# A fused layer's front: the first projection tile computed bank by bank beside the step products, modulation weights read in half chunks, running sums copied out in four pieces

## The chip, the cores and the metric

The kernel runs on one core of one Trainium2 chip. The metric is the device time of one execution in microseconds (us); smaller is better. Engines are named as the profile names them: PE (TensorE matmuls), PEld (its weight loads), DVE (VectorE), ACT (ScalarE), POOL (GpSimd), and SP (SyncE), which here only issues DMAs.

## The reference, cut to what matters

One layer over 2048 tokens of width 1024, float32. What the change touches is the beginning:

```python
mod = jax.nn.silu(c) @ w_ada + b_ada                 # 1 x 6144
sh1, sc1, g1, sh2, sc2, g2 = split(mod, 6)
h = layer_norm(x) * (1.0 + sc1) + sh1                # 2048 x 1024
u = h @ w_in                                         # z, xbc, dt_raw, sc_b, sc_c, sc_x, gates
dt = softplus(dt_raw + dt_bias);  la = dt * -exp(a_log)
a_cum = cumsum(la) in each chunk of 64               # the running sums of the scan
```

Behind it come a causal convolution, a chunked scan, an output mix, a mixture of experts and a last layer norm, all unchanged.

## The kernel before, in words

The program is a row of blocks with a barrier of all engines between them: `front` (L233), `decay` (L471), `whole_tiles` (L611) and then the rest. In a block each engine works through its own list in the order of the code, and a `wait_ge` holds everything behind it on that engine. SP's list is the order of the transfers.

**front.** `w_ada` (1024 x 6144) is read in 24 chunks of 128 rows x 2048 columns (1 MB), into a ring of three buffers `mod_w`; `load` (L192) of chunk i waits until chunk i-3 was used. `chunk` (L199) multiplies a chunk by silu(c) on PE: four products with one output row each, in four 32-column strips of the array, into `mod_ps_row`. Chunks 0 to 7 give shift and scale (needed at once), 8 to 15 and 16 to 23 give the four later vectors. After the first eight, a loop goes over 16 tiles t of 128 tokens: DVE takes mean and variance and normalizes (`norm`), PE turns the tile with eight transposes (`turn`, L335) into `nin_ps_t`, ACT scales and shifts it (`modulate`, eight instructions of 128x128) and rounds it to `h_hi`, DVE leaves the rest in `h_lo` (`low`). x comes into a ring of four buffers: `load_x(t)` waits until `turn(t-4)` is done. On PE `turn(t)` is followed, for eight of the first eleven t, by one chunk of the second group, and from t = 6 by `steps`, a quarter of the 24 products of h with the 32 columns `w_dt` for 512 tokens (a bank), six matmuls of 32x512. SP issues, for each t, first the chunk of this t and then the x of t+4.

**decay.** The last step products, 16 transposes, the eight chunks 16 to 23 (five of them only loaded here), and then, when DVE's chain of softplus has left `dec_la`, two products (L520, L521) and 16 small ones (L523) for the running sums; ACT copies them out of PSUM in one instruction (L542), SP stores them to `acum_scratch` and waits for the store.

**whole_tiles.** 56 tiles of the projection, of 96 matmuls 128x512 each (L166; four banks of 24). ACT rounds a tile's weights (`round_w`, L602), DVE takes the rest (`split_w`, L607), and PE waits for that. ACT's list begins with the rounding of tile 0, then works on the sums read back from `acum_scratch`, waits until three parts of them are stored (`parts_out`), and only then rounds tile 1 and drains tile 0 (L694, three DVE instructions L731, L697). Meanwhile POOL fills 17 blocks of `sum_scratch` with zeros, 512 KB each.

Of the kernel before, what the change touches and what calls it, by code (L numbers as in the profile page):

```python
# [23 lines left out]
F32 = mybir.dt.float32  # L24
# [146 lines left out]
class Rows:  # L171

    GROUP = 4
    W = GROUP * BANK
    STRIP = P // GROUP

    def __init__(self, ctx, nc, sem, sems):
        sb, ps = stack(ctx, nc, "mod")
        self.wa = [sb(f"w{i}", [P, self.W]) for i in range(3)]
# [3 lines left out]
        self.psR = [ps(f"row{i}", [P, BANK]) for i in range(2)]  # L183
        self.psH = [ps(f"heads{i}", [P, BANK]) for i in range(2)]
        self.w_in = sems("mod_w", len(self.wa))
# [6 lines left out]
    def load(self, sp, S, A, i):  # L192
        g, k = i // KD, i % KD
        wait(sp, self.chunk_done, i - len(self.wa) + 1)
        apart(sp, S)
        sp.dma_start(self.wa[i % len(self.wa)][:],
                     A["w_ada"][k * P:(k + 1) * P, g * self.W:(g + 1) * self.W]).then_inc(self.w_in[i % len(self.wa)], 16)

    def chunk(self, pe, S, i):  # L199
        g, k = i // KD, i % KD  # L200
        pe.wait_ge(self.w_in[i % len(self.wa)], 16 * (i // len(self.wa) + 1))
        for j in range(self.GROUP):
            last = pe.matmul(self.strip(self.psR[g % 2], j), S.silu_c[:, k:k + 1],
                             self.wa[i % len(self.wa)][:, j * BANK:(j + 1) * BANK], start=k == 0, stop=k == KD - 1)
        last.then_inc(self.chunk_done, 1)

    def add(self, dve, g):
        dve.wait_ge(self.chunk_done, (g + 1) * KD)
        dve.tensor_tensor(self.bias[g - 1][:], self.psR[g % 2][:], self.bias[g - 1][:], ALU.add).then_inc(self.row_added, 1)
# [10 lines left out]

def steps_of(pe, M, h_hi, h_lo, cols, ks=range(KD)):

    b = cols.start // BANK
    out = M.psH[b % 2][0:HEADS, cols.start - b * BANK:cols.stop - b * BANK]
# [7 lines left out]
def front(nc, A, S, sem, sems, M, h_hi, h_lo):  # L232


    with ExitStack() as ctx:
# [5 lines left out]
        NWA = len(M.wa)  # L241
        STRIP = P // GROUP
        assert W == 2 * D and NG == 3
        cT = sb("cT", [P, KD])
# [7 lines left out]
        kept = sb("kept", [P, BANK])  # L252
        b_up = M.heads[:, FF:2 * FF]
        psT = [ps(f"t{i}", [P, KD, P]) for i in range(2)]
        psC = M.psH[1][:, 0:BANK // P * GROUP].rearrange("p (m j) -> p m j", j=GROUP)
# [8 lines left out]
        def chunks_with(t):  # L264

            return [KD + i for i in range(KD) if i * 3 // 2 == t]

        with nc.Block() as block:
            @block.sync
            def _(sp):  # L270
                def load_w(i):
                    M.load(sp, S, A, i)

                def load_x(t):
                    wait(sp, transposed, t - R + 1)
# [3 lines left out]
                for i in range(KD):  # L279
# [3 lines left out]
                    if i == KD - 2:  # L283
                        load_x(0)
# [4 lines left out]
                sp.dma_start(S.dt_alog, A["a_log"][0].partition_broadcast(P)).then_inc(S.dt_in, 16)  # L289
                for t in range(TT):  # L290
                    for i in chunks_with(t):
                        load_w(i)
                    if t + R < TT:
                        load_x(t + R)
                for i in range(2 * KD, 2 * KD + NWA):
                    load_w(i)

            @block.gpsimd
            def _(pool):
# [8 lines left out]
                for part in M.bias:  # L308
                    pool.memset(part[:], 0.0).then_inc(bias_zero, 1)
                pool.wait_ge(bias_zero, 2)  # L310
                pool.wait_ge(M.chunk_done, KD)
                pool.dma_start(b_up, A["b_gu"][:, FF:2 * FF]).then_inc(bgu_in, 16)
                for g in range(1, NG):
                    for j in range(GROUP):
# [19 lines left out]
            def _(pe):  # L334
                def turn(t):  # L335
                    pe.wait_ge(normed, t + 1)
                    wait(pe, modulated, t - 1)
                    for k in range(KD):
                        last = pe.transpose(psT[t % 2][:, k, :], xt[t % R][:, k * P:(k + 1) * P], S.ident[:])
                    last.then_inc(transposed, 1)  # L340
                def steps(b, quarter):
                    if quarter == 0:
                        pe.wait_ge(dt_split, 1)
                        pe.wait_ge(split, 4 * (b + 1))
                        if b == 2:
                            pe.wait_ge(M.heads_kept, 1)
                    last = steps_of(pe, M, h_hi, h_lo, slice(b * BANK, (b + 1) * BANK), range(2 * quarter, 2 * quarter + 2))
# [4 lines left out]
                for part in M.psR:  # L352
                    pe.matmul(part[:], kept[:, 0:P], kept[:], start=True, stop=True)
                pe.wait_ge(silu_done, 1)
                for i in range(KD):
                    M.chunk(pe, S, i)
# [4 lines left out]
                for t in range(TT):  # L361
                    turn(t)
                    for i in chunks_with(t):
                        M.chunk(pe, S, i)
# [6 lines left out]
                pe.wait_ge(M.heads_kept, 2)  # L371
# [3 lines left out]
            def _(act):  # L375
# [4 lines left out]
                def modulate(t):  # L380
                    half = t % 2
# [2137 lines left out]
```

## Time and profile before

| | us |
|---|---|
| time, median of 3 runs | 6039.75 (6035.91 to 6048.47) |
| span of the profiled execution | 6038.1 |
| front (start to 112.17) | 112.2 |
| decay (to the first instruction of whole_tiles, 145.84) | 33.7 |
| whole_tiles, start to the first matmul of tile 3 (216.15) | 70.3 |

The profiled execution is shown by its span, from its first to its last instruction; it lies 1.65 us under the median of the runs, and a sum made against the span is moved up by that much. Over the whole span PE is busy 96%; in the first of the page's 40 slices, where the front and most of decay lie, 6 tenths.

### The profile page before, as it was taken

What the parts mean: (1) busy time and instruction counts of PE and PEld (TensorE: products, weight loads), DVE (VectorE), ACT (ScalarE), POOL (GpSimd) and SP (SyncE); (2) the same over time, 40 slices, a digit from 0 to 9 for tenths busy, and PEclk for the clock granted to TensorE, in tenths of its full rate; (3) what the DMA queues carried; (4) which work ended last, traced back from release to release, by engine and by line L of the source; (5) the groups of instructions that cost most, each with busy time, mean ns of one, the idle gap of its engine ahead of it and who ended that gap; (6) DMA issues with size and microseconds to landing.
All of it is one profiled execution on the core that took longest, in us unless ns stands there. A gap on an engine that the chain in (4) does not pass through costs nothing. (4 is left out here: it accounts for less than half of the span.)

```text
span 6038.1 us, 78550 instructions
## 1 busy us (share of the span) xinstructions
PE 5794.2 (96%) x27606; PEld 4706.1 (78%) x27606; DVE 4246.3 (70%) x3395; ACT 3136.3 (52%) x2857; POOL 1029.8 (17%) x746
## 2 busy tenths in 40 slices
PE   6999999998999989999969999999999999999997
PEld 2888888886777768887748888888888888888884
DVE  4333200224566665555779999999999999999996
ACT  5222111003444444442347777777777777777772
POOL 1000000002333320002501111111111111111113
PEclk7999999999999999999979999999999999999998
DMA  6321121113444455554338543316468359622365
GB/s 238 130 73 72 74 73 66 46 48 113 134 138 130 139 162 189 183 183 155 126 154 338 198 149 122 122 28 215 151 218 323 122 210 405 227 90 59 117 217 191
DMA packets 298556, 924.58 MB, mean 153 GB/s; under 512 B 25808, under 2 KB 163280, under 8 KB 260368
## 3 DMA queue, kind: packets, MB, share of 16 engines
q1 hardware_dynamic: 207696, 701.59, 31.7%
q0 software_dynamic: 40800, 170.84, 10.1%
q10 hardware_dynamic: 49920, 50.34, 2.4%
q8 instruction: 80, 1.31, 0.1%
q14 instruction: 60, 0.49, 0.0%
HBM read 744.27 MB, written 178.54 MB: 153 GB/s over the span
## 5 line engine op out<-in xcount | busy, mean ns | idle before, releaser
L2104 DVE TENSOR_TENSOR moe_w_lo<-keep_w_gu,moe_w_hi 128x2048 fp32r<-128x2048 f32 x648 | 1441.0, 2287 | 3.4 <-ACT moe_w_hi L2050 3.4
L2050 ACT CAST moe_w_hi<-keep_w_gu 128x2048 fp32r<-128x2048 f32 x648 | 1241.6, 1917 | 375.4 <-PE moe_ps_gu L1993 190.5
L2110 DVE TENSOR_TENSOR moe_w_lo<-moe_w_dn,moe_w_hi 128x2048 fp32r<-128x2048 f32 x324 | 734.3, 2288 | 31.7 <-ACT moe_w_hi L2060 31.7
L2060 ACT CAST moe_w_hi<-moe_w_dn 128x2048 fp32r<-128x2048 f32 x324 | 621.5, 1919 | 254.9 <-PE moe_ps_gu L1993 254.9
L1993 PE MATMUL moe_ps_gu<-moe_w_hi,moe_hT_hi 128*128 128x512 f32 x2592 | 702.9, 393 | 12.3 <-DVE moe_w_lo L2104 12.3
L166 PE MATMUL prj_ps_p<-h_hi,prj_w_hi 128*128 128x512 f32 x1792 | 698.3, 390 | 7.4 <-DVE prj_w_lo L607 7.4
L166 PE MATMUL prj_ps_p<-h_hi,prj_w_lo 128*128 128x512 f32 x1792 | 698.1, 390 | 0.0
L166 PE MATMUL prj_ps_p<-h_lo,prj_w_hi 128*128 128x512 f32 x1792 | 698.0, 390 | 0.0
L1993 PE MATMUL moe_ps_gu<-moe_w_lo,moe_hT_hi 128*128 128x512 f32 x2592 | 694.2, 390 | 0.0
L1993 PE MATMUL moe_ps_gu<-moe_w_hi,moe_hT_lo 128*128 128x512 f32 x2592 | 694.2, 390 | 0.0
L1993 PEld LDWEIGHTS moe_ps_gu<-moe_w_lo,moe_hT_hi 128*128 128x128 f32 x2592 | 487.6, 188 | 101.9
L1993 PEld LDWEIGHTS moe_ps_gu<-moe_w_hi,moe_hT_hi 128*128 128x128 f32 x2592 | 481.9, 188 | 108.7 <-issue 12.9
L1993 PEld LDWEIGHTS moe_ps_gu<-moe_w_hi,moe_hT_lo 128*128 128x128 f32 x2592 | 487.1, 188 | 101.4
L607 DVE TENSOR_TENSOR prj_w_lo<-h_w_in,prj_w_hi 128x1024 fp32r<-128x1024 f32 x80 | 97.7, 1221 | 530.0 <-ACT prj_w_hi L602 527.7
L2022 PE MATMUL moe_ps_down<-moe_w_hi,moe_aT_hi 128*128 128x512 f32 x1296 | 407.5, 396 | 2.6 <-DVE moe_aT_lo L2138 2.6
L2022 PE MATMUL moe_ps_down<-moe_w_lo,moe_aT_hi 128*128 128x512 f32 x1296 | 400.0, 390 | 0.0
L2022 PE MATMUL moe_ps_down<-moe_w_hi,moe_aT_lo 128*128 128x512 f32 x1296 | 399.4, 389 | 0.0
L166 PEld LDWEIGHTS prj_ps_p<-h_hi,prj_w_hi 128*128 128x128 f32 x1792 | 337.0, 188 | 77.7 <-DVE prj_w_lo L607 7.6
L166 PEld LDWEIGHTS prj_ps_p<-h_lo,prj_w_hi 128*128 128x128 f32 x1792 | 337.0, 188 | 70.0
L166 PEld LDWEIGHTS prj_ps_p<-h_hi,prj_w_lo 128*128 128x128 f32 x1792 | 336.9, 188 | 70.1
L731 DVE SCALAR_TENSOR_TENSOR prj_out<-prj_ps_p,prj_conv_w,prj_out 128x2047 f32<-128x2047 f32 (+2 forms) x72 | 169.1, 2349 | 246.2 <-ACT prj_out L694 239.6
L1032 ACT ACTIVATE ssd_m<-ssd_ps_acum,table_acum 128x128 f32<-128x128 f32 x512 | 139.7, 383 | 355.1 <-PE ssd_ps_s L1002 329.9
(325 smaller groups left out, 9528.1 us busy)
## 6 DMA issues: line engine op xcount, KB each, us to landing
keep_w_gu<-in_w_gu_t SPq DMA_DIRECT2D x128, 2048.0 KB, 9.1
moe_w_dn<-in_w_down_t SPq DMA_DIRECT2D x64, 2048.0 KB, 10.1
rows_scratch<-prj_out POOLq DMA_DIRECT2D x48, 1024.0 KB, 4.4
brn_w<-in_w_branch_t SPq DMA_DIRECT2D x64, 768.0 KB, 6.6
h_w_in<-in_w_in_t SPq DMA_DIRECT2D x80, 512.0 KB, 4.3
moe_b_gu<-b_gu_scratch SPq DMA_DIRECT2D x32, 1024.0 KB
mod_w<-in_w_ada SPq DMA_DIRECT2D x24, 1024.0 KB, 6.9
rows_scratch<-ssd_out ACTq DMA_DIRECT2D x96, 256.0 KB, 2.9
```

What stands on the lines that cost most here:

```text
L166: last = pe.matmul(out, lhs[a](k), rhs[b](k), start=(k == 0 and n == 0), stop=(k == steps - 1 and n == 2))
L607: dve.tensor_tensor(w_lo[s][:], w[:], w_hi[s][:].bitcast(F32), ALU.subtract).then_inc(w_split, 1)
L731: ins = dve.scalar_tensor_tensor(out=ob[s][:, shift:], in0=psP[s][:, :SEQ - shift], scalar=cw[:, bass.ds(i * CONV + CONV - 1 - shift, 1)], ...
L1032: last = act.activation(m[s][:, h, :], psA[:, h, :], ACT.Relu, scale=-1.0, bias=S.acum[:, col:col + 1])
L1993: last = pe.matmul(psG[:, c * BANK:(c + 1) * BANK], x[:, u, :], w[u % NB][:, c * BANK:(c + 1) * BANK], start=(u == 0 and m == 0), stop=(u ...
L2022: last = pe.matmul(psD[:, c * BANK:(c + 1) * BANK], x[:, k, :], w[b][:, j * D + c * BANK:j * D + (c + 1) * BANK], start=(k == 0 and m == 0 ...
L2050: act.copy(w_hi[n % NB][:], raw(w_gu, n)).then_inc(gu_hi, 1)
L2060: act.copy(w_hi[(GU + n) % NB][:], raw(w_dn, n)).then_inc(dn_hi, 1)
L2104: dve.tensor_tensor(w_lo[n % NB][:], raw(w_gu, n), w_hi[n % NB][:].bitcast(F32), ALU.subtract).then_inc(gu_lo, 1)
L2110: dve.tensor_tensor(w_lo[b][:], raw(w_dn, n), w_hi[b][:].bitcast(F32), ALU.subtract).then_inc(dn_lo, 1)
```

## The change

Three parts. In the front, `w_ada` is read in 48 half chunks of 128 x 1024 (512 KB) into a ring of four buffers, all of them in the front; each tile t takes two half chunks, and x's transfer comes ahead of them on SP. `turn` and `modulate` go in two halves of four transposes, each half with a PSUM tile of its own that is no longer doubled. The first projection tile's weights are read, rounded and split in the front, and its product is made there, `project_bank` behind each quarter of `steps` (banks 0 to 2), with the first half of bank 3 in decay and the second half in whole_tiles. In decay, the running sums go through two PSUM banks in four pieces. In whole_tiles, tile 1's weights are the first transfer, and the first rounding.

```diff
 class Rows:
+    HALF = W // 2
+    PARTS = 2 * KD
-        self.wa = [sb(f"w{i}", [P, self.W]) for i in range(3)]
...
+def project_bank(pe, S, w_hi, w_lo, h_hi, h_lo, b, ks=range(KD)):
+    cols = slice(b * BANK, (b + 1) * BANK)
+    for k in ks:
+        for n, (w, h) in enumerate(((w_hi, h_hi), (w_hi, h_lo), (w_lo, h_hi))):
+            last = pe.matmul(S.psP0[:, cols], w[:, k, :], h[:, k, cols], start=(k == 0 and n == 0), stop=(k == KD - 1 and n == 2))
+    return last
...
 def front(nc, A, S, sem, sems, M, h_hi, h_lo):
-            return [KD + i for i in range(KD) if i * 3 // 2 == t]
+            return range(PARTS + 2 * t, PARTS + 2 * t + 2)
...
                 def load_w(i):
-                    M.load(sp, S, A, i)
+                    g, k, half = i // PARTS, i // 2 % KD, i % 2
+                    wait(sp, M.chunk_done, i - NWA + 1)
...
                 def load_x(t):
-                    wait(sp, transposed, t - R + 1)
+                    wait(sp, transposed, 2 * (t - R + 1))
...
+                sp.dma_start(S.prj_w[:], A["w_in_t"][0:P, :].rearrange("p (k m) -> p k m", k=KD)).then_inc(S.prj_in, 16)
                 for t in range(TT):
+                    if t + R < TT:
+                        load_x(t + R)
                     for i in chunks_with(t):
                         load_w(i)
-                    if t + R < TT:
-                        load_x(t + R)
-                for i in range(2 * KD, 2 * KD + NWA):
-                    load_w(i)
...
+                def chunk(i):
+                    pe.wait_ge(w_in[i % NWA], 16 * (i // NWA + 1))
+                    if i == 2 * PARTS:
+                        pe.wait_ge(M.row_added, 1)
+                    for j in range(2):
+                        last = pe.matmul(M.strip(M.psR, 2 * half + j), S.silu_c[:, k:k + 1], wa[i % NWA][:, j * BANK:(j + 1) * BANK],
...
                 def turn(t):
                     pe.wait_ge(normed, t + 1)
+                    for half in range(2):
+                        wait(pe, modulated, 2 * t + half - 1)
...
                 def steps(b, quarter):
+                    ks = range(2 * quarter, 2 * quarter + 2)
...
+                    project_bank(pe, S, S.w_hi0, S.w_lo0, h_hi, h_lo, b, ks)
...
                     for b in range(2):
-                        if t == 4 * b + 12:
+                        if t == 4 * b + 10:
                             keep_heads(b)
...
 def decay(nc, A, S, sem, sems, M, h_hi, h_lo):
-                sp.dma_start(S.prj_w[:], A["w_in_t"][0:P, :].rearrange("p (k m) -> p k m", k=KD)).then_inc(S.prj_in, 16)
-                for i in range(2 * KD + len(M.wa), 3 * KD):
-                    M.load(sp, S, A, i)
-                sp.wait_ge(copied, 1)
+                sp.wait_ge(copied, 4)
...
-                for i in range(2 * KD, 3 * KD):
-                    M.chunk(pe, S, i)
+                project_bank(pe, S, S.w_hi0, S.w_lo0, h_hi, h_lo, 3, range(4))
...
+                for b in range(4):
+                    wait(pe, copied, b - 1)
+                    for t in range(4 * b, 4 * b + 4):
+                        last = pe.matmul(psAT[b % 2][0:HEADS, t % 4 * P:(t % 4 + 1) * P], la[:, t * HEADS:(t + 1) * HEADS], S.tri[:],
...
+                for b in range(4):
+                    act.wait_ge(turned, b + 1)
+                    act.copy(acT[:, b * BANK:(b + 1) * BANK], psAT[b % 2][0:HEADS, :]).then_inc(copied, 1)
...
 def whole_tiles(nc, A, S, sem, sems, h_hi, h_lo, w_hi, w_lo, gb, params, w_split, done, load_w, round_w, split_w):
-                apart(sp, S)
+                load_w(sp, 1)
...
-                load_w(sp, 1)
...
+                    if isinstance(q, int) and n == 0:
+                        project_bank(pe, S, w_hi[0], w_lo[0], h_hi, h_lo, 3, range(4, KD)).then_inc(done, 1)
+                        return
...
-                round_w(act, 0, 0)
+                round_w(act, 1, 1)
```

SP's list at the start of the tile loop of the front, before (`nin_transposed` counts turned tiles, `mod_chunk` used chunks; the first row is the chunk of t = 0, the second the x of t = 4 into the first of four buffers):

```order
L196 DMA mod_w2<-in_w_ada 128x2048 [waits mod_chunk]
L277 DMA nin_x0<-in_x 128x1024 [waits nin_transposed]
L196 DMA mod_w0<-in_w_ada 128x2048 [waits mod_chunk]
L277 DMA nin_x1<-in_x 128x1024 [waits nin_transposed]
L277 DMA nin_x2<-in_x 128x1024 [waits nin_transposed]
L196 DMA mod_w1<-in_w_ada 128x2048 [waits mod_chunk]
```

and SP's list at the same place in the changed kernel, for t = 0 and 1 (`nin_w` are the half chunks):

```order
L280 DMA nin_x0<-in_x 128x1024 [waits nin_transposed]
L275 DMA nin_w0<-in_w_ada 128x1024 [waits mod_chunk]
L275 DMA nin_w1<-in_w_ada 128x1024 [waits mod_chunk]
L280 DMA nin_x1<-in_x 128x1024 [waits nin_transposed]
L275 DMA nin_w2<-in_w_ada 128x1024 [waits mod_chunk]
L275 DMA nin_w3<-in_w_ada 128x1024 [waits mod_chunk]
```

The chunk of a tile stood ahead of the x that waits for this tile's turn; its two half chunks now stand behind it, for t = 0 to 11. For t = 12 to 15 there is no x left to load.

PE's list at t = 6, before (L339 is the turn, L203 the chunk, L227 a quarter of the step products):

```order
L339 MATMUL nin_ps_t0<-keep_ident,nin_x2 128x128 [waits nin_modulated,nin_normed]
L339 MATMUL nin_ps_t0<-keep_ident,nin_x2 128x128 x7
L203 MATMUL mod_ps_row1<-mod_w0,table_silu_c 1x512 [waits mod_w0]
L203 MATMUL mod_ps_row1<-mod_w0,table_silu_c 1x512 x3
L227 MATMUL mod_ps_heads0<-h_hi,mod_dt_hi 32x512 [waits nin_split,nin_dt_split]
L227 MATMUL mod_ps_heads0<-h_lo,mod_dt_hi 32x512
```

and PE's list at t = 6 in the changed kernel (L357 turn, L347 half chunks, L212 step products, L222 the projection), from the second half of the turn to the next turn:

```order
L357 MATMUL nin_ps_t1<-keep_ident,nin_x2 128x128 x3
L347 MATMUL mod_ps_row<-nin_w0,table_silu_c 1x512 [waits nin_w0]
L347 MATMUL mod_ps_row<-nin_w0,table_silu_c 1x512
L347 MATMUL mod_ps_row<-nin_w1,table_silu_c 1x512 [waits nin_w1]
L347 MATMUL mod_ps_row<-nin_w1,table_silu_c 1x512
L212 MATMUL mod_ps_heads<-h_hi,mod_dt_hi 32x512 [waits nin_split,prj_w_split,nin_dt_split]
...
L222 MATMUL prj_ps_p0<-h_hi,h_w_hi0 128x512
L222 MATMUL prj_ps_p0<-h_lo,h_w_hi0 128x512
...
L357 MATMUL nin_ps_t0<-keep_ident,nin_x3 128x128 [waits nin_modulated,nin_normed]
```

Behind each turn PE now waits for two landings, and six matmuls 128x512 are added to each quarter of the step products, ahead of the next turn.

## Rows read from the trace of the kernel before

**Rows 1.** Busy time by stretch; x counts instructions, then PE's granted clock, DMA share, GB/s.

```profile
0.00:32.20 32.20, 18.35 (x77) 3.84 (x77) 4.94 (x13) 3.37 (x5) 5.87 (x17) 0.71 0.86 344
32.20:112.17 79.97, 57.02 (x288) 30.25 (x288) 53.19 (x90) 66.65 (x162) 10.72 (x13) 0.77 0.60 224
112.17:145.84 33.67, 19.94 (x141) 8.15 (x140) 12.25 (x15) 9.01 (x10) 1.95 (x4) 0.81 0.49 180
145.84:216.15 70.31, 67.94 (x288) 55.97 (x289) 23.55 (x12) 17.04 (x11) 10.98 (x20) 0.94 0.57 203
```

**Rows 2.** Who waited for whom, first 150 us: total us, times, longest.

```profile
PE mod_ps_row L203 <- DMA mod_w<-in_w_ada: 36.0, 18, 5.7
```

**Rows 3.** Timeline of SP in the front: start, length; one refill of x and chunk.

```profile
44.90 0.33 SPq L277 DMA_DIRECT2D nin_x<-in_x  x1
56.76 0.33 SPq L277 DMA_DIRECT2D nin_x<-in_x  x1
57.20 0.37 SPq L196 DMA_DIRECT2D mod_w<-in_w_ada  x1
```

**Rows 4.** Timeline of PE in the front, tiles 3 to 6.

```profile
50.88 1.89 PE L203 MATMUL mod_ps_row<-mod_w,table_silu_c 128*1 128x512 f32 x8 [5.21 <-DMA mod_w<-in_w_ada]
52.70 1.97 PE L339 MATMUL nin_ps_t<-keep_ident,nin_x 128*128 128x128 f32 x8
54.60 1.04 PE L203 MATMUL mod_ps_row<-mod_w,table_silu_c 128*1 128x512 f32 x8
55.57 1.09 PE L339 MATMUL nin_ps_t<-keep_ident,nin_x 128*128 128x128 f32 x8
62.95 1.89 PE L203 MATMUL mod_ps_row<-mod_w,table_silu_c 128*1 128x512 f32 x8 [4.13 <-DMA mod_w<-in_w_ada]
```

**Rows 5.** DMA issues, stretch 85 to 90 us: KB each, us to landing.

```profile
nin_x<-in_x SPq DMA_DIRECT2D x2, 512.0 KB, 3.5
```

**Rows 6.** Timeline of PE, projection: two neighbours early in tile 0; first matmuls of tiles 1, 2, 3.

```profile
148.81 0.63 PE L166 MATMUL prj_ps_p<-h_lo,prj_w_hi 128*128 128x512 f32 x1
149.23 0.63 PE L166 MATMUL prj_ps_p<-h_hi,prj_w_lo 128*128 128x512 f32 x1
172.63 0.39 PE L166 MATMUL prj_ps_p<-h_hi,prj_w_hi 128*128 128x512 f32 x1
194.39 0.39 PE L166 MATMUL prj_ps_p<-h_hi,prj_w_hi 128*128 128x512 f32 x1
216.15 0.39 PE L166 MATMUL prj_ps_p<-h_hi,prj_w_hi 128*128 128x512 f32 x1
```

**Rows 7.** Timeline of PE at the front's end: first and last of 24.

```profile
107.83 0.36 PE L227 MATMUL mod_ps_heads<-h_hi,mod_dt_hi 128*32 128x384 f32 x1
111.84 0.34 PE L227 MATMUL mod_ps_heads<-h_hi,mod_dt_lo 128*32 128x384 f32 x1
```

**Rows 8.** Timeline of ACT in the front: a copy of step products, a tile's modulation.

```profile
89.90 0.57 ACT L395 COPY mod_heads<-mod_ps_heads 32x512 f32<-32x512 f32 x1
90.57 2.84 ACT L385 ACTIVATE nin_h<-nin_ps_t,table_modT 128x128 f32<-128x128 f32 x8
```

**Rows 9.** Timeline of decay, from the end of DVE's chain to the store.

```profile
126.04 0.69 DVE L566 SCALAR_TENSOR_TENSOR dec_la<-table_dt,dec_a 128x512 f32<-128x512 f32 x1
134.06 2.08 PE L520 MATMUL mod_ps_heads<-dec_la,keep_tri 128*128 128x512 f32 x2
137.18 3.68 PE L523 MATMUL dec_ps_acumT<-keep_tri,dec_la 128*32 128x128 f32 x32
140.90 1.86 ACT L542 COPY mod_heads<-dec_ps_acumT 32x2048 f32<-32x2048 f32 x1 [1.53 <-PE dec_ps_acumT L523]
142.84 0.34 SPq L507 DMA_DIRECT2D acum_scratch<-mod_heads  x1
```

**Rows 10.** Timeline of ACT and DVE at the projection's start.

```profile
145.86 1.05 ACT L602 CAST prj_w_hi<-h_w_in 128x1024 fp32r<-128x1024 f32 x1 [3.10 <-PEq L498]
170.00 1.05 ACT L602 CAST prj_w_hi<-h_w_in 128x1024 fp32r<-128x1024 f32 x1 [11.84 <-DMA parts_scratch<-prj_out]
172.83 2.07 ACT L694 ACTIVATE prj_out<-prj_ps_p,prj_conv_b,prj_conv_w 128x2048 f32<-128x2048 f32 x1 [1.79 <-PE prj_ps_p L166]
184.97 1.23 DVE L607 TENSOR_TENSOR prj_w_lo<-h_w_in,prj_w_hi 128x1024 fp32r<-128x1024 f32 x1 [2.92 <-ACT prj_w_hi L602]
```

**Rows 11.** DMA issues, stretch 112 to 114 us: a weight tile, nothing beside it.

```profile
h_w_in<-in_w_in_t SPq DMA_DIRECT2D x1, 512.0 KB, 3.7
```

More of the change, by code:

```diff
@@ L190, in strip @@
         return t[j * self.STRIP:j * self.STRIP + 1, :]
-    def load(self, sp, S, A, i):
-        g, k = i // KD, i % KD
-        wait(sp, self.chunk_done, i - len(self.wa) + 1)
-        apart(sp, S)
[L196 to L205, printed above, removed]
     def add(self, dve, g):
-        dve.wait_ge(self.chunk_done, (g + 1) * KD)
-        dve.tensor_tensor(self.bias[g - 1][:], self.psR[g % 2][:], self.bias[g - 1][:], ALU.add).then_inc(self.row_added, 1)
+        dve.wait_ge(self.chunk_done, (g + 1) * self.PARTS)
+        dve.tensor_tensor(self.bias[g - 1][:], self.psR[:], self.bias[g - 1][:], ALU.add).then_inc(self.row_added, 1)
     def store(self, pool, S, g):
@@ L240, in front @@
         NG = 6 * D // W
-        NWA = len(M.wa)
+        NWA = 4
         STRIP = P // GROUP
+        PARTS = M.PARTS
         assert W == 2 * D and NG == 3
+        wa = [sb(f"w{i}", [P, M.HALF]) for i in range(NWA)]
+        w_in = sems("nin_w", NWA)
         cT = sb("cT", [P, KD])
@@ L334, in _ @@
             def _(pe):
+                def chunk(i):
+                    g, k, half = i // PARTS, i // 2 % KD, i % 2
+                    pe.wait_ge(w_in[i % NWA], 16 * (i // NWA + 1))
+                    if i == PARTS:
+                        pe.wait_ge(first_kept, 1)
+                    if i == 2 * PARTS:
+                        pe.wait_ge(M.row_added, 1)
+                    for j in range(2):
+                        last = pe.matmul(M.strip(M.psR, 2 * half + j), S.silu_c[:, k:k + 1], wa[i % NWA][:, j * BANK:(j + 1) * BANK],
+                                         start=k == 0, stop=k == KD - 1)
+                    last.then_inc(M.chunk_done, 1)
                 def turn(t):
                     pe.wait_ge(normed, t + 1)
[L337 to L340, printed above, removed]
+                    for half in range(2):
+                        wait(pe, modulated, 2 * t + half - 1)
+                        for k in range(KH):
+                            m = half * KH + k
+                            last = pe.transpose(psT[half][:, k, :], xt[t % R][:, m * P:(m + 1) * P], S.ident[:])
+                        last.then_inc(transposed, 1)
                 def steps(b, quarter):
@@ L343, in steps @@
                         pe.wait_ge(dt_split, 1)
+                        pe.wait_ge(S.w_split, 1)
                         pe.wait_ge(split, 4 * (b + 1))
-                        if b == 2:
-                            pe.wait_ge(M.heads_kept, 1)
-                    last = steps_of(pe, M, h_hi, h_lo, slice(b * BANK, (b + 1) * BANK), range(2 * quarter, 2 * quarter + 2))
+                        wait(pe, M.heads_kept, b)
+                    ks = range(2 * quarter, 2 * quarter + 2)
+                    last = steps_of(pe, M, h_hi, h_lo, slice(b * BANK, (b + 1) * BANK), ks)
                     if quarter == 3:
                         last.then_inc(M.heads_done, 1)
+                    project_bank(pe, S, S.w_hi0, S.w_lo0, h_hi, h_lo, b, ks)
                 pe.wait_ge(consts, 5)
-                for part in M.psR:
-                    pe.matmul(part[:], kept[:, 0:P], kept[:], start=True, stop=True)
+                pe.matmul(M.psR[:], kept[:, 0:P], kept[:], start=True, stop=True)
                 pe.wait_ge(silu_done, 1)
-                for i in range(KD):
-                    M.chunk(pe, S, i)
+                for i in range(PARTS):
+                    chunk(i)
                 pe.wait_ge(first_kept, 1)
@@ L686, in ahead @@
                 def ahead(n, s):
-                    round_w(act, n + 1, 1 - s)
+                    if not (isinstance(n, int) and n == 0):
+                        round_w(act, n + 1, 1 - s)
                     act.wait_ge(done, n + 1)
@@ L723, in ahead @@
                 def ahead(n, s):
-                    split_w(dve, n + 1, 1 - s)
+                    if not (isinstance(n, int) and n == 0):
+                        split_w(dve, n + 1, 1 - s)
                 def xbc(n, i, s):
```

110 lines of the change are left out of this document (61 added, 49 removed).

## The prediction, on record before the result

> **What bounds the kernel now.** I read the busy time by stretch first. From tile 3 of the projection on, PE is busy nearly all the time and nothing of this change is left, so what the change is worth is decided in the first 216.15 us [rows 1]: there PE is busy for 67.94 of 70.31 us in the projection, but for 18.35 of 32.20 and 57.02 of 79.97 in the front and 19.94 of 33.67 in decay, and ACT and DVE are not full there either. The front moves 344 GB/s in its first 32.20 us and 224 GB/s behind that, with a DMA share of 0.60: it is not limited by transfers as such, but by who waits for which. The chain that ended last is no help, it covers the end of the program only. The list of waits says it: PE stood 36.0 us for chunks of modulation weights, 18 times [rows 2]. The timeline shows one such wait. SP sends the x of a later tile as soon as a turn is done, and a chunk behind it; the x at 44.90 and at 56.76, the chunk 0.44 us later; PE starts on these chunks at 50.88 and 62.95, 5.98 and 6.19 us after the x [rows 3, 4]. In between PE does nothing: the turn of the next tile stands behind the chunk in its list. So 1.5 MB behind a turn cost 6.1 us from issue to use, and what the front pays is how many tiles pay that in full. Before, only eight chunks stand in the tile loop, and each is issued behind the turn of the tile before its own.
>
> **The change: the front.** SP's list in the changed kernel has, for t = 0 to 11, the x of tile t+4, which waits for turn(t), and behind it the two half chunks that PE wants right behind turn(t). SP takes its list in order, so these half chunks cannot leave before turn(t) has ended; PE takes its list in order, so turn(t+1) cannot start before they are used. Each of twelve tiles therefore pays one full round trip, and neither the ring of four nor the smaller transfers can shorten it. The bytes of a tile are as in the waits above, 0.5 MB of x and two halves of 1 MB, so the trip is 6.1 us, and 0.1 us for SP to notice the end of the turn (turn at 55.57 for 1.09 us, x at 56.76 [rows 3, 4]): 6.2.
>
> Then the PE work of a tile. A chunk after such a wait took 1.89 us, one without a wait ahead of it 1.04; a turn 1.97 and 1.09 [rows 4]: after an idle stretch of 5.21 us PE runs at the lower of its two levels (1.2 GHz), and is back at the higher (2.4 GHz) some matmuls later. The half chunks stand in two strips each instead of four, so each half runs for as long as a whole chunk; their first lands some 1.3 us ahead of the second (x alone takes 3.5 us and x with 1 MB 6.1 [rows 3 to 5], so half a MB adds 1.3), so about one chunk time lies behind the second landing: 1.89. A matmul of 512 columns goes every 0.42 us at the lower level and every (194.39 - 172.63) / 96 = 0.227 at the higher [rows 6].
>
> - Tiles 0 to 5: 6.2 + 1.89 + 1.5 for the turn (between its two rows, since PE has then worked for 3 us) = 9.6 each, 57.6.
> - Tiles 6 to 11: 6.2 + 1.89 + 12 matmuls, two of them still slow (0.84 + 2.27 = 3.1), + a turn at 1.1 = 12.3 each, 73.8. Once in this stretch ACT copies the step products (0.57) ahead of the modulation of the tile that PE's next turn must wait for (half of 2.84, twice [rows 8]); 1.4 us of it lie beside the last six matmuls. I take 2.0. Together 75.8.
> - Tiles 12 to 15 have no x ahead, their half chunks leave two tiles early: 1.1 + 1.04 + 2.7 = 4.8 each, and such a copy once more: 21.2.
> - Behind the loop: 24 matmuls instead of 12, 5.4; the 24 of 384 columns as before, from 107.83 to the end at 112.17, 4.3 [rows 1, 7].
>
> The front up to the first turn carries the same bytes through the same pipe: 32.2, unchanged [rows 1]. Sum: 32.2 + 57.6 + 75.8 + 21.2 + 5.4 + 4.3 = 196.5, where it was 112.2: **+84.3**. ACT's modulation and rounding of a tile (2.84, and 1.05 for a cast of 128x1024 [rows 8, 10]) and DVE's work lie inside the waits. The 84 matmuls of tile 0 made early are counted: 72 in the tiles, 12 in decay. Rounding and splitting its weights (1.05 and 1.23 [rows 10]) lies in the same waits, of an early tile; without that cover it would be 2.3. Bounds: every turn, chunk and matmul at the higher level gives 8.3 and 11.0 a tile, 16 less; all at the lower 10.1 and 15.3, 21 more.
>
> Where a page bears on it: the Trainium skill, "DMA: Bandwidth & Descriptors", Rules for kernel authors, wants 1 MiB or more in a DMA and a wait placed late behind an early issue. The first would make halves slower; in the rows above a 0.5 MB x and a 1 MB chunk sent together need 6.1 us, not 3.5 and more one after the other, so latency is paid once, and the first rule costs nothing here; the second is what twelve tiles go against. The page's fit for one DMA (section Anatomy of one DMA, stated for GpSimd's path: 2.0 us and bytes over 436 GB/s) would, as an estimate, make three in a row 9.6 us and the sum 41 us larger.
>
> **Decay.** DVE's chain ends at 126.04 + 0.69 = 126.73; PE starts on it at 134.06, since chunks 16 to 23 stand ahead [rows 9]. They are gone; the 12 matmuls put there take 2.7 us beside DVE's chain. Gain 7.3. The running sums: one copy of 1.86 behind all matmuls becomes four of 0.57 [rows 8], three beside matmuls: 1.2 less. The store and the barrier behind it stay. **-8.5**; if the pieces wait for one another, -7.
>
> **Projection.** Tile 1 started at 172.63, 26.8 us into the block, behind all of tile 0; of that 12 matmuls are left, 5 us at the lower level. Tile 1's weights, now first in the list, need 3.7 us [rows 11], 1.05 and 1.23 [rows 10]: tile 1 starts 6 us into the block and ends at 29 to 30. But tile 2 wants weights that ACT rounds only after it has drained tile 0, and ACT still waits for the stored parts, which landed at 170.00, 24.2 us into the block [rows 10], beside POOL's zeros, which have not moved. From ACT's drain at 172.83 to the end of the split at 186.20 it is 13.4 us [rows 10]. So tile 2 starts at 24.2 + 13.4 = 37.6, PE having idled for 8 us, and with ten matmuls at the lower level (2.0) ends at 37.6 + 2.0 + 21.8 = 61.4, where it ended at 70.3 [rows 1, 6]: **-8.9**. A wait has taken the place of half the gain; without it -18, with the stores 5 us later -4.
>
> Sum: 84.3 - 8.5 - 8.9 = +66.9 on a span of 6038.1, 6105.0, and 1.65 for the median of the runs: **6107**.
>
> **The rivals.**
> 1. *The forecast:* the twelve round trips decide, 6088 to 6128 by the bounds above. 0.81.
> 2. *The same, but PE at the lower level throughout, and trips of 7 us* where POOL's and SP's transfers meet: +21 and +10, 6138. For it: each wait of over 4 us shown was followed by a slow chunk [rows 4]. Against it: a chunk at 54.60 is fast again after 3.7 us of work. Beyond 6128: 0.07.
> 3. *Each transfer pays its own latency:* three of 3.5 us one behind the other, 10.5 instead of 6.1, 12 times: +53, 6160. It is what the 1 MiB rule of the Trainium skill's DMA page would mean. Against it stand 5.98 and 6.19. 0.03.
> 4. *No difference:* the half chunks do get ahead of the turns (PE's turn is not the last thing SP waits for), then a tile takes what its engines need: about 4 (ACT) for six tiles, 1.1 + 2.1 + 2.7 = 5.9 (PE) for ten, with the copies 87: front 32.2 + 87 + 9.7 = 129, +17, which decay and projection give back: 6039. 0.05.
> 5. *Faster:* the matmuls moved into the front fall into waits that PE has there anyway (57.02 of 79.97 busy [rows 1]), and the front grows by less than 5 us, so that -17.4 of decay and projection remain in the main: 6023 to 6027. The point is 5 us over 16 tiles, 0.3 a tile; a single exposed trip of 6 us ends it. 0.04.
>
> **How the numbers follow.** Case 1 is the predicted time. Its bounds, narrowed since not all tiles will lie at one end, and the projection's -18 to -4, give 6088 to 6128; outside lie 0.07, 0.03, 0.05 and 0.04. A difference under 0.2% (12 us) cannot be told from none here. Slower 0.91, same 0.05, faster 0.04.
>
> **What would show it.** Right: PE waiting about 4.9 us for the first half chunk behind each of the turns 0 to 11, and not behind 12 to 15; SP's x issued 0.1 us behind every turn; the front at 190 to 205 us and decay at 25; PE idle some 8 us ahead of the third projection tile. Wrong: half chunks that have landed when a turn ends, or a front under 130 us; then the order on SP is not what holds PE, and the first step above fails.

## The result, and the profile after

The changed kernel takes 6128.39 us (median of 4 runs, 6125.28 to 6129.29) against 6040.39 (4 runs, 6035.91 to 6048.47): a ratio of 1.0143, interval 1.0131 to 1.0156, slower by 88 us. 6107 was forecast, with a range of 6088 to 6128; the median lies at the upper end of it, 0.4 us past. The sign holds and so does the mechanism of the front; the projection's share of the forecast does not, and the sum is 21 us short. The profiled execution has a span of 6127.7 us.

Busy time by stretch, of the changed kernel, cut at the first turn, the end of the front, the end of decay and the first matmul of the fourth projection tile, columns as in [rows 1]:

```profile
0.00:35.67 35.67, 21.55 (x75) 2.98 (x75) 4.83 (x13) 3.36 (x5) 4.87 (x15) 0.94 0.86 306
35.67:206.87 171.20, 106.33 (x424) 46.63 (x424) 54.66 (x91) 68.51 (x163) 10.76 (x14) 0.73 0.40 139
206.87:232.85 25.98, 13.48 (x88) 9.45 (x89) 12.24 (x15) 9.35 (x13) 1.98 (x5) 0.80 0.05 11
232.85:302.98 70.13, 52.25 (x205) 42.15 (x205) 22.33 (x11) 15.86 (x10) 10.91 (x20) 0.83 0.58 204
```

Against [rows 1] the front has grown by 94.7 us (206.87 for 112.17), decay has shrunk by 7.7, and the projection's stretch is as long as before (70.13 for 70.31) with 15.7 us less work for PE in it. In the front DMA has fallen from 224 to 139 GB/s: there is more to move and it moves more slowly, so something is waiting to be sent.

PE and SP of the changed kernel around tile 1, timeline (L357 the turn, L347 the half chunks, L280 x, L275 the half chunks' transfers):

```profile
46.33 1.97 PE L357 MATMUL nin_ps_t<-keep_ident,nin_x 128*128 128x128 f32 x8
53.25 3.12 PE L347 MATMUL mod_ps_row<-nin_w,table_silu_c 128*1 128x512 f32 x8 [4.95 <-DMA nin_w<-in_w_ada]
56.30 1.97 PE L357 MATMUL nin_ps_t<-keep_ident,nin_x 128*128 128x128 f32 x8
48.39 0.33 SPq L280 DMA_DIRECT2D nin_x<-in_x  x1
48.83 0.84 SPq L275 DMA_DIRECT2D nin_w<-in_w_ada  x2
```

The turn ends at 48.30, SP sends x at 48.39, PE stands for 4.95 us and starts the next turn at 56.30, 8.0 us behind the end of the last (7.9 to 8.7 in the twelve tiles, 8.2 on average). The list of waits for 35.67 to 206.87 (total, times, longest) has this twelve times, once for each of the turns 0 to 11:

```profile
PE mod_ps_row L347 <- DMA nin_w<-in_w_ada: 61.7, 12, 5.5
```

ACT at the projection's start, timeline, and the first matmul of the third tile and of the fourth:

```profile
244.59 1.91 ACT L742 CAST prj_cx<-prj_c 32x2048 fp32r<-32x2048 f32 x1 [6.04 <-DMA prj_c<-acum_scratch]
265.22 2.06 ACT L724 ACTIVATE prj_out<-prj_ps_p,prj_conv_b,prj_conv_w 128x2048 f32<-128x2048 f32 x1 [14.40 <-DMA parts_scratch<-prj_out]
276.27 1.03 ACT L628 CAST h_w_hi<-h_w_in 128x1024 fp32r<-128x1024 f32 x1
278.70 0.79 PE L166 MATMUL prj_ps_p<-h_hi,h_w_hi 128*128 128x512 f32 x1 [15.36 <-DVE h_w_lo L633]
302.98 0.39 PE L166 MATMUL prj_ps_p<-h_hi,prj_w_hi 128*128 128x512 f32 x1
```

The block starts at 232.85. The stored parts have landed when ACT goes on at 265.22, 32.4 us into it, where it was 24.2 [rows 10]; the third tile starts at 45.9 us instead of the forecast 37.6, behind 15.4 us of idle PE instead of 8.

### The profile page after: what moved, and what is told of

The parts are those of the page before. It is cut to its first block and busy times, and to the rows that moved or that the text cites. A ratio compares the mean times of both kernels' runs of the same rounds, so it can differ in the third digit from the quotient of the medians.

```text
span 6127.7 us, 78601 instructions
## 1 busy us (share of the span) xinstructions
PE 5822.6 (95%) x27604; PEld 4707.4 (77%) x27604; DVE 4250.3 (69%) x3395; ACT 3131.9 (51%) x2860; POOL 1031.5 (17%) x745
## 5 line engine op out<-in xcount | busy, mean ns | idle before, releaser
L166 PE MATMUL prj_ps_p<-h_hi,h_w_hi 128*128 128x512 f32 x864 | 337.2, 390 | 15.4 <-DVE h_w_lo L633 15.4
L166 PE MATMUL prj_ps_p<-h_hi,prj_w_hi 128*128 128x512 f32 x896 | 349.4, 390 | 2.5 <-DVE prj_w_lo L633 2.5
L166 PE MATMUL prj_ps_p<-h_lo,prj_w_hi 128*128 128x512 f32 x896 | 349.0, 390 | 0.0
L166 PE MATMUL prj_ps_p<-h_hi,prj_w_lo 128*128 128x512 f32 x896 | 349.0, 390 | 0.0
L166 PE MATMUL prj_ps_p<-h_lo,h_w_hi 128*128 128x512 f32 x864 | 337.1, 390 | 0.0
L166 PE MATMUL prj_ps_p<-h_hi,h_w_lo 128*128 128x512 f32 x864 | 337.0, 390 | 0.0
L1997 POOL COPY moe_home_i<-keep_slot_home 128x1 int32 (+1 forms) x81 | 138.3, 1707 | 952.0 <-ACT moe_rows L2106 952.0
```

The costliest lines, as they stand in the source:

```text
L166: last = pe.matmul(out, lhs[a](k), rhs[b](k), start=(k == 0 and n == 0), stop=(k == steps - 1 and n == 2))
L1997: pool.tensor_copy(home_i[:], S.slot_home[:, bass.ds(i, 1)]).then_inc(homed, 1)
```

## The experiments

Times of runs are medians; spans and stretches are of the one profiled execution of each.

**1. Weights ahead of x.** SP's loop in the front:

```diff
-                    if t + R < TT:
-                        load_x(t + R)
                     for i in chunks_with(t):
                         load_w(i)
+                    if t + R < TT:
+                        load_x(t + R)
```

> The changed kernel with one edit: in SP's tile loop of the front, the two half chunks of tile t stand ahead of the x of tile t+4 again. The same bytes, the same PE work, the same ring. Theory A (the round trip behind each turn is what the front pays): the half chunks of a tile leave one turn earlier, so the trip of 6 us lies beside the chunk, the products and the next turn; PE's waits of 5.1 us behind turns 0 to 11 shrink to 2 us or less, tiles 0 to 5 take 4.5 to 6.5 us instead of 10.2, tiles 6 to 11 take 6 to 8 instead of 13.2, the front ends at 125 to 145 instead of 206.9, the kernel takes 6045 to 6068. Rival B (it is PE's own work: the added matmuls and the lower clock): the tiles keep 9 us and more, the front ends above 190, 6110 to 6128. Rival C (twelve tiles are limited by the rate of the transfers, 1.5 MB in 6 us, whatever the order): tiles 0 to 11 all take 6 us or more even where PE has less work than that, the front ends at 145 to 160, 6068 to 6083.

6060.33 us, 68 less than the changed kernel, by moving two lines; 63 of them lie in the front. Stretches from the first turn to tile 6, and to tile 12, and PE's waits for half chunks from 36 to 144 us:

```profile
36.09:71.05 34.96, 24.07 (x97) 8.30 (x97) 23.34 (x42) 24.65 (x61) 8.88 (x10) 0.72 0.76 280
71.05:110.25 39.20, 32.03 (x170) 16.63 (x169) 23.11 (x39) 26.43 (x64) 2.40 (x4) 1.00 0.75 269
PE mod_ps_row L347 <- DMA nin_w<-in_w_ada: 16.0, 12, 4.1
```

5.8 us for each of tiles 0 to 5 and 6.5 for 6 to 11, where it was 10.2 and 13.2; the front ends at 143.65. A holds and B falls: PE does the same work. But A expected waits of 2 us or less, and tiles 0, 2, 4, 6 and 8 still wait 2.3 to 4.1 us, so C was not yet excluded for tiles 0 to 5.

**2. Weights two places ahead**, with the half chunks of tile t+1 ahead of x(t+4), and those of tile 0 ahead of the loop, behind x(1):

```diff
+                load_x(1)
+                for i in chunks_with(0):
+                    load_w(i)
...
+                    if t + 1 < TT:
+                        for i in chunks_with(t + 1):
+                            load_w(i)
                     if t + R < TT:
                         load_x(t + R)
-                    for i in chunks_with(t):
-                        load_w(i)
```

> The changed kernel with SP's tile loop in the front reordered once more: the two half chunks of tile t+1 stand ahead of the x of tile t+4 (those of tile 0 ahead of the loop), so that no half chunk stands behind a turn of its own or the neighbouring tile; the ring stays at four. With the half chunks ahead of x by one place only, PE still waited 2.3 to 4.1 us before every second tile. Theory A (a trip is hidden if it can begin early enough): those waits go too, tiles 0 to 5 take 4.4 to 5.2 us each (1.5 MB at 306 to 344 GB/s) instead of 5.8, tiles 6 to 11 6.0 to 6.4, the front ends at 126 to 138 instead of 143.7, 6040 to 6055. Rival J (four buffers are two tiles' halves, refilled only when used: one trip in two tiles stays whatever the order): waits of 2 us or more before every second tile, the front at 140 to 146, 6056 to 6063.

6045.57 us (1.0008 of the kernel before, interval 0.9999 to 1.0017); the front ends at 126.79, 80 us earlier. The same two stretches, and what PE waited for from 34.66 to 126.79:

```profile
34.66:63.72 29.06, 22.40 (x97) 8.19 (x97) 20.92 (x37) 23.41 (x58) 8.33 (x10) 0.72 0.90 336
63.72:96.06 32.34, 29.99 (x169) 16.41 (x169) 23.95 (x43) 27.13 (x67) 2.39 (x4) 1.00 0.93 326
PE nin_ps_t L361 <- ACT nin_h L409: 6.8, 10, 1.1
PE mod_ps_row L351 <- DMA nin_w<-in_w_ada: 3.7, 3, 1.9
```

4.8 and 5.4 us a tile: A, and against J and C. The same bytes move at 336 GB/s, at a DMA share of 0.90 and 0.93, so the transfers are nearly full; but PE waits for a half chunk only three times, in the first six tiles, and in tiles 6 to 11 it is busy for 29.99 of 32.34 us. In the tile loop the ring of four was no limit.

**3. The same order in the kernel before**, x put ahead of its whole chunk there (the first edit's reverse):

> The kernel before with one edit: in SP's tile loop of the front the x of tile t+4 stands ahead of the chunk of tile t, as in the changed kernel. Everything else (whole chunks, ring of three, nothing of the projection in the front) is that of before. Theory A (the order alone exposes a trip for each chunk that stands behind its own turn): each of the eight tiles with a chunk pays some 5 us of waiting, 40 in all, where the loop's chunks cost 18.5 before, the front ends 15 to 30 us later at 127 to 142, 6055 to 6070. Rival T (whole chunks and a ring of three are refilled late anyway, so the order costs nothing here): the front within 5 us of 112, 6035 to 6046.

6080.95 us, 1.0063 (1.0048 to 1.0079). Stretches to the first turn, and from there to the end of the front:

```profile
0.00:35.55 35.55, 19.89 (x77) 3.83 (x77) 4.93 (x13) 3.37 (x5) 5.86 (x17) 0.70 0.81 304
35.55:152.44 116.89, 60.38 (x288) 30.85 (x288) 52.80 (x90) 66.81 (x162) 10.93 (x13) 0.70 0.42 156
```

A's direction, beyond its range: the front ends 40.3 us later than before, not 15 to 30, and 36.9 of them lie in the loop. PE now waits 6.0 to 8.2 us eight times instead of the 5 that I took from the half chunks; a whole chunk can be started on only when all of it has landed. The order alone slows both kernels. And the first turn stands at 35.55 where it was at 32.20, with the first eight chunks' code untouched: so that stretch differs by 3 us between two kernels with the same ring. In this trace PE started the first chunk 0.4 us later and took 1.88 us for it instead of 1.19, and the first refill of the ring, which waits for that chunk, left at 8.85 us instead of 7.77; why the clock stood lower there no run shows.

**4. The first 16 half chunks without the ring**, into a place of their own (`h_lo`'s, not yet in use):

```diff
+        def buffer(i):
+            g, k, half = i // PARTS, i // 2 % KD, i % 2
+            if g == 0:
+                return S.stage[:, k, half * M.HALF:(half + 1) * M.HALF]
+            return wa[i % NWA][:]
...
-                    wait(sp, M.chunk_done, i - NWA + 1)
+                    if g > 0:
+                        wait(sp, M.chunk_done, i - NWA + 1)
```

> The changed kernel with the first 16 half chunks going to a place of their own (where h_lo will stand later), so that SP sends them without waiting for the ring of four; the ring serves the other 32 as before. Theory H (the ring of 2 MB, where it was 3 MB, keeps fewer bytes under way): the last of the 16 lands at 25 to 27 us instead of 30.9, the first turn starts at 29 to 33 instead of 35.7, and all behind it is as much earlier: 6122 to 6126. Rival I (half chunks as such move slower than whole ones): the last lands at 29 us or later and the first turn stays at 35 or more, 6126 to 6130.

One run, 6119.37 us: 9 less than the changed kernel, where H had 2 to 6. The first turn stands at 32.09, 3.6 us earlier, and the front ends at 201.09:

```profile
0.00:32.09 32.09, 17.90 (x75) 3.17 (x75) 4.94 (x13) 3.37 (x5) 5.39 (x16) 0.84 0.90 350
```

H by its marks, and against I: sent without a wait, half chunks move at 350 GB/s, as whole ones did at 344 [rows 1]. Four kernels without the ring for them (4, 9, 10 and 11) have the first turn at 31.5 to 32.1, seven with the ring of four at 34.7 to 36.1. What is left of the 9 us lies outside the stretch that the edit touches.

**5. The early products later**, the 72 of banks 0 to 2 made in whole_tiles:

```diff
 def steps(b, quarter):
-                    project_bank(pe, S, S.w_hi0, S.w_lo0, h_hi, h_lo, b, ks)
...
 def tile(q, s):
+                        for b in range(3):
+                            project_bank(pe, S, w_hi[0], w_lo[0], h_hi, h_lo, b)
```

> The changed kernel with the 72 early products of tile 0 (banks 0 to 2) taken out of the front and made in whole_tiles, ahead of the second half of bank 3. Theory A (each tile of the front is a chain of trip, chunk, products and turn, so products add to it): tiles 6 to 11 become 1.5 us shorter each, tiles 12 to 15 some 1.4, the end 2.7, the front ends some 17 us earlier at 190; in whole_tiles tile 1 starts some 16 us later than 7.0 us into the block, but tile 2 is held by the stored parts until 45.9 us into it anyway, so the block loses 0 to 2; in all 6112. Rival D (the early products lie in waits that PE has in the front anyway, the fifth case of the prediction): the front stays at 206.9 and whole_tiles loses 0 to 2, 6128 to 6130.

6108.36 us, 20 less than the changed kernel. The front ends at 193.74, 13.1 earlier (A, a little less than the 17): the products lay on the chain. The surprise is whole_tiles, which got shorter too:

```profile
220.05:284.35 64.30, 64.30 (x276) 52.95 (x277) 22.33 (x11) 15.98 (x10) 10.93 (x20) 0.97 0.63 222
```

PE is busy for the whole 64.30 us: 72 products more, and the fourth tile 5.8 us earlier in the block than in the changed kernel. (The five kernels that leave this block as it is, the changed one and numbers 1, 2, 4 and 8, took 66.2 to 70.1 us for it, so the gain is at least 1.9.) The products fill the time in which the third tile's weights wait for the stored parts. So in the changed kernel the early products bought nothing where they were taken away and cost 13 us where they were put.

**6. The zeros later**, POOL's fill behind the first tile's output:

```diff
                 pool.wait_ge(zeroed, 1)
+                pool.wait_ge(act_out, 1)
                 for t in range(TT + 1):
```

> The changed kernel with POOL's zero fill of 17 x 512 KB in whole_tiles held until ACT has finished the output of the first tile. Theory E (the zeros delay the sums' read-back, the three stores of parts and the weights of tile 2): the sums land some 6.5 us into the block instead of 11.7, the last part some 18 instead of 32.3, the third tile starts at about 31 instead of 45.9 us into the block, PE waits 1 to 2 us ahead of it instead of 15.4, the fourth tile starts at 55 to 57 instead of 70.1; 6112 to 6116. Rival F (the read-back and the stores take that long by themselves, and SP's own issue times): third tile at 43 us or later, 6126 to 6129. Rival G (the zeros only move the delay: they then meet the weights and stores of the next tiles): third tile at 31, but a wait of 5 us or more ahead of the fourth or fifth, 6120 to 6128. The front is unchanged.

6111.5 us, 17 less. The start of whole_tiles:

```profile
231.60:284.37 52.77, 49.92 (x205) 40.44 (x206) 22.33 (x11) 15.96 (x10) 10.89 (x20) 0.94 0.59 203
```

E, with a little more than its gain: the third tile starts 30.9 us into the block behind 0.7 us of idle PE, the fourth at 52.8, 13 us or more below the 66.2 to 70.1 of number 5, and no later one waits. Transfers of this run, 231.5 to 248 us, and of the changed kernel, 232 to 256 (KB each, median us to landing):

```profile
parts_scratch<-prj_out SPq DMA_DIRECT2D x2, 256.0 KB, 2.6
prj_c<-acum_scratch SPq DMA_DIRECT2D x1, 256.0 KB, 3.3
```
```profile
sum_scratch<-prj_zero POOLq DMA_DIRECT2D x17, 512.0 KB, 11.8
parts_scratch<-prj_out SPq DMA_DIRECT2D x2, 256.0 KB, 10.2
prj_c<-acum_scratch SPq DMA_DIRECT2D x1, 256.0 KB, 8.5
```

A store of 256 KB takes 2.6 us alone and 10.2 beside POOL's fill. The Trainium skill, "DMA: Bandwidth & Descriptors", Rules for kernel authors, says that DMAs issued from different engines run on the same 16 DMA engines and interleave; these rows agree.

**7. The sums first on SP**, the zeros left where they are:

```diff
+                sp.dma_start(sums, S.acum_d).then_inc(sums_in, 16)
                 load_w(sp, 1)
...
-                sp.dma_start(sums, S.acum_d).then_inc(sums_in, 16)
```

> The changed kernel with one edit: in whole_tiles the read-back of the sums is SP's first transfer, ahead of tile 1's weights and the four small parameters (it was sixth, 3.3 us into the block); POOL's zeros stay where they are. Theory P (the place on SP is what made the stored parts late): the sums land 3 to 6 us into the block instead of 11.7, the last part at 24 to 27 instead of 32.3, the third tile starts at 37 to 41 instead of 45.9, the fourth at 61 to 66 instead of 70.1, 6118 to 6124. Rival Q (beside the zeros every store takes 7 us and more, wherever it stands): the last part at 29 or later, third tile at 42.5 or later, 6124 to 6129.

6118.52 us, and P at every mark: the block starts at 232.08, the read-back takes 4.2 us, the third tile starts at 272.05 (40.0 us into the block), the fourth at 295.82 (63.7).

```profile
232.08:295.82 63.74, 52.94 (x205) 42.60 (x205) 22.32 (x11) 15.74 (x10) 10.90 (x20) 0.87 0.63 224
prj_c<-acum_scratch SPq DMA_DIRECT2D x1, 256.0 KB, 4.2
parts_scratch<-prj_out SPq DMA_DIRECT2D x2, 256.0 KB, 8.1
```

Q falls by its marks, though its premise is seen: beside the zeros the stores still take 8.1 us. In the five kernels with the read-back in its old place it took 6.4 to 8.9 us, and the third tile started at 41.7 to 45.9; 4.2 and 40.0 lie outside of both.

**8. Work put into the waits:**

```diff
                     turn(t)
+                    if 6 <= t < 12:
+                        for k in range(10):
+                            pe.matmul(S.psP0[:, 3 * BANK:SEQ], S.w_hi0[:, k % KD, :], h_hi[:, k % KD, 0:BANK], start=True, stop=True)
```

> The changed kernel with work added that nothing uses: in tiles 6 to 11, between the turn and the wait for the first half chunk, PE makes ten more matmuls 128x512 into a bank that is free then. They need 2.3 to 4.2 us and the wait is 4.9 to 5.4, so they end ahead of the landing. Theory N (the lower clock behind each wait costs time, because PE stood still): the granted clock in tiles 6 to 11 rises, the first matmuls behind the wait go at 0.23 instead of 0.42 us, chunk and products get 1.5 to 2.5 us shorter in each of six tiles, the front ends 9 to 15 us earlier, 6113 to 6119. Rival O (the clock is not set by what PE did just before): chunk and products as long as before, 6126 to 6130, or later by what the ten overrun.

6116.19 us: inside N's range, but by luck. Tiles 6 to 11, in this run and in the changed kernel:

```profile
95.85:171.31 75.46, 55.76 (x231) 29.20 (x230) 21.55 (x37) 25.25 (x61) 2.39 (x4) 0.90 0.43 153
```
```profile
96.90:176.12 79.22, 46.98 (x170) 19.25 (x169) 21.55 (x37) 25.29 (x61) 2.39 (x4) 0.72 0.41 146
```

The granted clock rises from 0.72 to 0.90, the unused matmuls counted in, and the six tiles are 3.8 us shorter, 0.6 each and not 1.5 to 2.5. The ten end ahead of the landing, PE stands for 2.7 to 3.1 us more, and in tiles 6, 8 and 11 the second half chunk and the first four or five matmuls behind it still run at the lower level. The other 8 us of the 12 are not shown to come from it: the front as a whole is 4.8 shorter, and 3.9 lie in the start of whole_tiles, which is untouched here.

**9. The three together** (edits 2, 4 and 6):

> The changed kernel with three edits together: half chunks of tile t+1 ahead of the x of tile t+4, the first 16 half chunks without the ring, the zero fill of whole_tiles held until the first tile's output is finished. If the three places found so far are all that the change loses, they add up: first turn at 32, the front ends at 120 to 134, decay takes 26, the fourth tile of the projection starts 53 to 55 us into whole_tiles, so at 199 to 215 where the kernel before had 216.15, 6022 to 6040. Rival K (each of them only moves a transfer into another's way: with SP and POOL both sending early, the read-back or the weights of later tiles get slower): fourth tile after 216, 6040 to 6055.

6025.34 us, 0.9974 of the kernel before (0.9964 to 0.9984): faster than both. First turn at 31.91, front to 122.10, fourth tile at 201.68, 14.5 us ahead of [rows 6]:

```profile
147.82:201.68 53.86, 50.81 (x204) 41.18 (x205) 22.33 (x11) 15.96 (x10) 10.89 (x20) 0.91 0.58 198
```

The gains nearly add up, 103 us where the three alone had 83, 9 (of one run) and 17; K falls.

**10. The three together, with the early products later:**

> The kernel with the three edits together, and the 72 early products of tile 0 made in whole_tiles instead of the front. In whole_tiles this costs some 11.5 us (fourth tile at 64.3 instead of 52.8 us into the block, as the two single runs had it). Theory L (once no trip is exposed, PE is what the front waits for from tile 6 on): the front gets shorter by 13 to 17 us, 2 to 6 us less than with the early products. Theory M (transfers set the front's pace, and the early products lie beside them): the front gets shorter by 8 us or less, 4 to 11 us more than with the early products.

6032.33 us (0.9983, 0.9974 to 0.9992). M by its numbers: the front gets 4.8 us shorter (117.27), whole_tiles 10.4 longer (64.26 for 53.86). That it is the transfers which then set the front's pace is not shown. Once the trips are hidden, the early products are worth 7 us: they lengthen the front by less than half of what they save in whole_tiles.

**11. Three more on top of 9**: the sums first, tile 1's weights loaded in decay, seven eighths of bank 3 in decay:

> The kernel with the three edits together (half chunks ahead, first 16 without the ring, zeros later) and three more: the sums' read-back first on SP in whole_tiles, tile 1's weights loaded in decay already, and seven eighths of bank 3 instead of half in decay's wait for DVE. If the start of whole_tiles is limited by tile 1's weights and then by the stored parts, tile 1 starts 2.5 to 4 us into the block instead of 7.4, the third tile at 26 to 30 instead of 32.0, the fourth at 49 to 52 instead of 53.9, decay unchanged at 26: 2 to 5 us less than with the three edits alone, 6018 to 6024. Rival S (PE must wait for the stored parts all the same, now ahead of the third tile): third tile at 31 or later with a wait ahead of it, 6024 to 6028.

6023.01 us, 0.997 (0.9959 to 0.9981), the fastest kernel here, 2 us below number 9, with intervals that overlap. Tile 1 starts 2.3 us into the block instead of 7.4, the third tile at 28.3 behind 1.7 us of idle PE, the fourth at 50.2; S, which had the third tile at 31 or later, falls.

## Why the prediction was right, and where it was short

**Right: the first step.** The half chunks behind an x that waits for the turn expose one trip in each of twelve tiles. Shown by 1 and 2 (two orders, the same work, 68 and 83 us) and by 3 in the other kernel. From the end of a turn to the end of its chunks 8.2 us were measured on average, 6.2 + 1.89 = 8.09 forecast. Rival 3 falls with it, which had 10.5 for the trip alone. So does rival 2, in the main: trips of 7 us were not seen (8.2 less the chunk's 1.89 is 6.3), and PE was at the lower level in the turns and chunks of tiles 0 to 5, but not throughout in 6 to 11. So does rival 4: the half chunks did not get ahead of the turns. With the order put right (number 2) the front took 126.8 us, where rival 4 had 129; its terms were not right one by one (1.04 us for two half chunks that have landed, not 2.1; 4.8 for an early tile, not 4). Tiles 12 to 15 and what is left of the front took 30.75 us, forecast 21.2 + 5.4 + 4.3 = 30.9. Rival 5 falls by number 5: the products did not fall into waits.

**Short by 3.6 and 3.4: tiles 0 to 5 and 6 to 11** (61.2 for 57.6, 79.2 for 75.8). The turn's "1.5, between its two rows" was 1.97 in tiles 0 to 5, 2.8 of the 3.6: PE was still at the lower level after each wait (granted clock 0.61 over these tiles). In tiles 6 to 11 it was not two of twelve matmuls that went 0.43 us apart but none to six, tile by tile, 2.6 of the 3.4.

**Short by 3.5: "the front up to the first turn: 32.2, unchanged".** It was 35.7. Number 4 shows that waiting for the ring of four buffers costs this much. Whether the ring of three whole chunks costs it as well stays open: that one had 32.20 once and 35.55 once.

**Right within 0.8: decay.** -7.7, forecast -8.5. The 7.3 for the chunks came, of the 1.2 for the pieces only 0.3. From the first product to the store's issue it is 8.50 us (221.31 to 229.81) against 8.78 [rows 9]. Products and copies of the changed kernel:

```profile
221.31 2.07 PE L540 MATMUL dec_ps_a<-dec_la,keep_tri 128*128 128x512 f32 x2 [8.45 <-DVE dec_la L592]
223.18 1.91 PE L541 MATMUL dec_ps_e<-dec_la,keep_ones 128*128 128x512 f32 x2
225.02 1.44 PE L546 MATMUL mod_ps_heads<-keep_tri,dec_la 128*32 128x128 f32 x8
229.12 0.57 ACT L564 COPY mod_heads<-mod_ps_row 32x512 f32<-32x512 f32 x1 [0.30 <-PE mod_ps_row L546]
```

The small products and copies end 0.9 us sooner, but PE has stood for 8.45 us and makes the two large products in 3.7 us, where it took 3.1 coming straight from the chunks.

**Failed: the projection's -8.9**; it was -0.2. The step said that the stored parts land 24.2 us into the block beside zeros "which have not moved". The zeros had not, the read-back of the sums had. Before (SP's issue, and transfers from 145.5 to 162 us), and SP's issue in the changed kernel:

```profile
147.72 0.44 SPq L658 DMA_DIRECT2D prj_c<-acum_scratch  x1
prj_c<-acum_scratch SPq DMA_DIRECT2D x1, 256.0 KB, 4.2
parts_scratch<-prj_out SPq DMA_DIRECT2D x2, 256.0 KB, 8.9
```
```profile
236.10 1.18 SPq L685 DMA_DIRECT2D prj_c<-acum_scratch  x1
```

Tile 1's weights and the parameters stand ahead of it; it was issued 3.3 instead of 1.9 us into the block and took 8.5 instead of 4.2. ACT had the sums 5.6 us later, and the stores behind them added 2.6 (10.2 us for one where it was 8.9). The rest of the step held: with 32.4 in the place of 24.2 its own sum has the third tile at 45.8 and the fourth at 69.6, where 45.9 and 70.1 were measured. Number 7 undoes the order alone and gives the third tile at 40.0, within 2.4 us of the forecast 37.6, and a gain of 6.6; number 6 removes the zeros themselves and gives 17.5, near the -18 named for a start without that wait. The prediction's own bound, "with the stores 5 us later -4", named the direction and stopped short: they came 8 us later.

Behind the fourth tile the changed kernel takes 2.8 us longer (5824.7 for 5821.9 us) in code that is the same; nothing here explains that, and runs of one kernel differ by more.

**Luck: the range.** The errors that count all have the same sign. The upper bound was made from PE at the lower level in all twelve tiles, and of the 22.7 us by which the span missed only some 6 are of that kind; the ring's 3.5 were in none of its terms, and of the projection's 8.7 its term for late stores had 4.9. That the time still lies at its edge is luck. (The bound itself is 20 above the sum and not 21: 6.2 + 1.89 + 5.04 + 1.97 is 15.1 a tile, not 15.3.) The front, too, ended at 206.87, past the 190 to 205 that were to show it.

## What to carry to other kernels

On a queue that is served in order, a transfer that waits for the present step must not stand ahead of one that this step's successor needs; order them by when each can be sent. Here that was worth 68 and 83 us, and the depth of the ring 3.5. Before crediting work moved into an earlier stage, look at what the stage it leaves will wait for next, and what the stage it enters has on its chain. A chain of small round trips is the one to protect from a bulk fill that nobody waits for: hold the fill back.

## What the runs showed that I had not expected

- Unused work put into PE's waits made the useful work behind them faster (granted clock 0.72 to 0.90 with the unused work counted in), but only by 0.6 us a tile.
- With x ahead, PE waits 4.8 to 5.5 us for half chunks and 6.0 to 8.2 for whole ones, but it is done no sooner: from the end of a turn to the end of its chunk work it is 7.9 to 8.7 us with halves and 7.8 to 8.4 with whole chunks, but for two of the eight (9.1 and 10.1). The Trainium skill, "Perfetto Trace Analysis", DMA Optimizations, says that smaller pieces may let some start sooner; these two runs agree, and nothing ended sooner by it. (The two kernels differ in more than this.)
- The same 256 KB store took 2.6 us alone and 10.2 beside the fill; that one fill, moved, was worth 17 us, 13 or more of them beyond what the block differs by from kernel to kernel.
